# A split-precision encoder step: row chunks of 416, 416 and 256 columns, and one 512-wide matmul for two halves of x

## The chip, the cores and the metric

The kernel runs on one core of a Trainium2 chip. The metric is the device time of one launch in microseconds (us), from before the first instruction to after the last output has landed; the figure for a kernel is the median of its runs.

## The reference

One step of a two-layer streaming encoder, for 1024 prompt rows and 64 sample rows together. Each layer is a mixer and a gated feed-forward network (FFN) with a short convolution. Cut to what matters here:

```python
D_MODEL, SEQ, DEC_SEQ, DEPTH, D_FF = 1024, 1024, 64, 2, 2816
for i in range(DEPTH):
    # layer 0: differential attention || causal pooling; layer 1: windowed attention with sinks
    z = rmsnorm(h, norm_attn[i]) @ w_in            # 1024 -> 2048 (layer 0) or 1280 (layer 1)
    h = h + mixer(z) @ w_out                       # 1024 -> 1024
    up = rmsnorm(h, norm_ffn[i]) @ w_up            # 1024 -> 5632: gate and value
    c = conv_b + sum(ext[:, j:j + S] * conv_w[j] for j in range(3))   # ext: two older rows, then up
    gate, val = split(c)
    h = h + (silu(gate) * val) @ w_down            # 2816 -> 1024
y = rmsnorm(h, norm_final)
```

Everything is fp32 and must come out at nearly fp32 precision.

## The kernel before

**Layout.** Activations lie transposed: 128 channels on the partitions, the R = 1088 rows of the batch (1024 prompt, 64 sample) along the free dimension. A tensor of 1024 channels is KT = 8 such tiles, and `H` (named resid in the trace) holds the residual stream.

**Split products.** Each activation and each weight is a pair of fp32r tensors, hi and lo (`xhi`, `xlo`, `whi`, `wlo`; in the FFN `uphi`, `uplo`, `dhi`, `dlo`, `hhi`, `hlo`). ScalarE makes the hi part by a cast, VectorE the lo part by a subtraction (`split_lo`, line 1352). A product of one 128x128 weight tile with one activation tile is three matmuls: hi by hi, hi by lo, lo by hi. The text calls this a *term*. A matmul is preceded by a weight load of its own.

**Chunks.** The output of one tile of 128 channels has 1088 columns and stands in three banks of PSUM, one for each of the CHUNKS (0, 384), (384, 384), (768, 320). So a term is nine matmuls. Set s of banks (0 to 2, or 3 to 5) is written while the other is read. Two helpers issue nearly all of them: `products` (line 238) does one term over all three chunks; `by_chunk` (line 247; its matmuls have line 250 in the profile) does all terms of a tile for the first chunk, then for the second, then for the third.

**Who reads the banks.** VectorE, in a fixed order. The mixer's input tiles are multiplied by the row's norm (`scaled_by_row`, line 351) or go into `uT` (line 1414). Up tiles go through `extend` (lines 1602 to 1607) into a buffer with room for the older rows; ScalarE and VectorE then apply the three taps (`taps`, lines 1615 and 1618). Down tiles and output-projection tiles are added into `H` (`down`, line 1681; `add_residual`, line 1535).

**The FFN loop.** Per layer there are NB = 11 blocks; block 0 starts the pipeline, the others are alike. In block i TensorE does an up tile (gate), then `down(i)`, eight down tiles of two terms each that alternate between the two sets of banks, then three more up tiles of eight terms each. VectorE's order around `down` is: end the previous value tile (extend, taps, gate, lo part of h), lo part of a weight tile, extend of the gate tile, evacuation of down tile 0, two taps, evacuation of down tiles 1 and 2, lo part of a weight tile, evacuation of tiles 3 to 7. TensorE waits before down tile k for the evacuation of down tile k - 2, or, for tiles 0 and 1, for the extend that frees the set.

**Around the loop.** A stage starts with the norm's row factors: TensorE spreads them over the partitions in three pieces in the middle of the stage's second tile (`norm_bcast_after`), VectorE copies them (`rB`), and only then evacuates that stage's first two tiles. The FFN's last value tile (`last_value`, line 2321) is read in two parts, cut at the third chunk. In layer 1 the last eight down tiles are done chunk by chunk (`down_last_chunks`, line 2270), to let the output leave early.

Of the kernel before, what the change touches and what calls it, by code (L numbers as in the profile page):

```python
# [48 lines left out]
CHUNKS = [(0, 384), (384, 384), (768, 320)]  # L49
# [10 lines left out]
def build(nc, io):  # L60
    ctx = ExitStack()
    with ctx:
# [24 lines left out]
        def region_x(tag, off):  # L87

            return at(f"xhi{tag}", off, [P, KT, R], F32R), at(f"xlo{tag}", off + KT * R * 4, [P, KT, R], F32R)
# [38 lines left out]
        class FfnBuffers:  # L128
            def __init__(self, tag, off, h_at, up_at):
                self.hhi = at(f"hhi{tag}", off + h_at, [P, 2, R], F32R)  # L130
                self.hlo = at(f"hlo{tag}", off + h_at + 8704, [P, 2, R], F32R)
# [33 lines left out]
        yN = at("yN", R0, [P, RT, D])  # L165

# [78 lines left out]
        def by_chunk(s, terms, after=None):  # L245

            for c, (a, width) in enumerate(CHUNKS):
                for k, (wh, wl, xh, xl) in enumerate(terms):
                    for n, (w, x) in enumerate(((wh, xh), (wh, xl), (wl, xh))):
                        last = nc.tensor.matmul(PS[:, 3 * s + c, 0:width], w, x[:, a:a + width],  # L250
                                                start=(k == 0 and n == 0), stop=(k == len(terms) - 1 and n == 2))
                    if after:
                        after(c * len(terms) + k)
            return last

        made = {}

        def S(name):

            if name not in made:  # L260
# [5 lines left out]
        LAYER_COUNT = {"in_raw0": 128, "in_raw1": 128, "in_hi": 16, "in_lo": 16, "in_mm": 16, "in_ev": 16,  # L266
                       "in_rope": 8, "in_rz": 8, "in_sw": 8, "op_raw0": 64, "op_raw1": 64, "op_hi": 8, "op_lo": 8, "op_mm": 8, "pq_raw0": 64, "pq_raw1": 64, "pq_hi": KT, "pq_lo": KT, "pq_mm": 3 * KT, "pq_ev": 3 * KT,
# [80 lines left out]
        def scaled_by_row(s, dst, off=0):  # L348
# [2258 lines left out]
```

## Time and profile before

| | |
|---|---|
| median of 3 runs | 2410.93 us (2410.16 to 2411.07) |
| profiled execution | 2413.16 us, of which the program's span is 2411.0 us |
| TensorE busy | 2353.1 us of the span (98%) |
| TensorE weight loads busy | 2274.3 us (94%) |
| VectorE busy | 1375.4 us (57%) |
| ScalarE busy | 805.6 us (33%) |
| granted TensorE clock, mean | 0.991 of full speed |

Times in the rows are microseconds from the start of the span. A busy time is a union of intervals that overlap: a matmul's recorded length (some 330 ns here) holds its way through the array, and the next one starts long before it ends. What a matmul costs is therefore read from one start to the next. "Waits" are told by the engine's idle time before an instruction and by what ended it.

### The profile page before, as it was taken

To read this page: it belongs to the slowest core of one execution; us is meant where nothing else is said; L and a number is where in the kernel's file an instruction comes from. 1 tells how busy PE (TensorE), PEld (TensorE's weight loads), DVE (VectorE), ACT (ScalarE), POOL (GpSimd) and SP (SyncE) were. 2 spreads that over 40 slices of the span, in tenths; PEclk is the share of its full clock that TensorE was granted. 3 is DMA by queue.
4 is the path that set the end of the run, shared out by engine and by line. 5 is a ranking of instruction groups with operands and counts; after the bars stand their busy time and mean duration, and the time that the engine had idled before them with its cause. 6 is when DMAs were issued, how large, how long until landed. Compare 5 with 4: busy or idle time off the path is not lost.

```text
span 2411.0 us, 36418 instructions
## 1 busy us (share of the span) xinstructions
PE 2353.1 (98%) x15001; PEld 2274.3 (94%) x15001; DVE 1375.4 (57%) x1943; ACT 805.6 (33%) x1432; POOL 218.3 (9%) x145
## 2 busy tenths in 40 slices
PE   8998898999999999999999999999999999999998
PEld 7998677999999999999999977999999999999997
DVE  4444666655556555555665677436555555555557
ACT  5333566422222222222235587223222212222224
POOL 3445001000000000000022044000000000000003
PEclk9999899999999999999999999999999999999999
DMA  5112100211111111111102110121111101111102
GB/s 158 54 49 69 43 10 14 71 53 53 52 35 36 51 35 52 52 45 42 35 1 67 29 31 5 50 70 53 52 35 52 52 35 52 35 35 52 52 1 76
DMA packets 108803, 111.15 MB, mean 46 GB/s; under 512 B 3448, under 2 KB 98719, under 8 KB 108716
## 3 DMA queue, kind: packets, MB, share of 16 engines
q1 hardware_dynamic: 103780, 107.47, 13.9%
q10 hardware_dynamic: 4936, 2.47, 0.4%
q8 instruction: 61, 1.00, 0.2%
q14 instruction: 26, 0.21, 0.0%
HBM read 99.98 MB, written 9.42 MB: 45 GB/s over the span
## 4 chain that ended last, share of the span: by engine, by line
PE 92%; DVE 4%; ACT 2%; issue 1%; POOL 1%; POOLq 0%; ACTq 0%; DVEq 0%
PE PS L250 75%; PE PS L241 3%; PE PS L2055 2%; PE PS L387 2%; PE PS L2494 1%; PE PS L2089 1%; PE PS L2431 1%; PE PS L2073 1%; PE PS L2270 1%; PE PS L2321 1%; DVE xlo L1353 1%; PE PS L2450 1%; PE PS L1979 1%; PE PS L2526 0%; DVE nm L1474 0%
## 5 line engine op out<-in xcount | busy, mean ns | idle before, releaser
L250 PE MATMUL PS<-xhi,uphi_f 128*128 128x384 f32 (+1 forms) x2016 | 658.8, 327 | 0.0
L250 PE MATMUL PS<-xhi,uplo_f 128*128 128x384 f32 (+1 forms) x2016 | 658.2, 326 | 0.0
L250 PE MATMUL PS<-xlo,uphi_f 128*128 128x384 f32 (+1 forms) x2016 | 657.8, 326 | 0.0
L250 PEld LDWEIGHTS PS<-xhi,uphi_f 128*128 128x128 f32 x2016 | 378.9, 188 | 0.5
L250 PEld LDWEIGHTS PS<-xlo,uphi_f 128*128 128x128 f32 x2016 | 378.8, 188 | 0.4
L250 PEld LDWEIGHTS PS<-xhi,uplo_f 128*128 128x128 f32 x2016 | 379.0, 188 | 0.0
L250 PE MATMUL PS<-hhi_f,dlo_f 128*128 128x384 f32 (+1 forms) x996 | 326.3, 328 | 0.0
L250 PE MATMUL PS<-hhi_f,dhi_f 128*128 128x384 f32 (+1 forms) x996 | 325.3, 327 | 0.8 <-issue 0.8
L250 PE MATMUL PS<-hlo_f,dhi_f 128*128 128x384 f32 (+1 forms) x996 | 325.5, 327 | 0.0
L1681 DVE TENSOR_TENSOR resid<-PS,resid 128x768 f32<-128x768 f32 x320 | 216.7, 719 | 178.4 <-PE PS L250 178.4
L250 PE MATMUL PS<-xhi,whi 128*128 128x384 f32 x744 | 245.8, 330 | 1.0 <-DVE wlo L1352 1.0
L250 PE MATMUL PS<-xhi,wlo 128*128 128x384 f32 x744 | 243.4, 327 | 0.0
L250 PE MATMUL PS<-xlo,whi 128*128 128x384 f32 x744 | 243.2, 327 | 0.0
L1087 ACT COPY edge<-ext_f 128x4 f32 (+1 forms) x86 | 17.0, 198 | 521.8 <-DVE ext_f L1607 521.8
L250 PEld LDWEIGHTS PS<-hhi_f,dhi_f 128*128 128x128 f32 x996 | 186.9, 188 | 1.3 <-issue 1.3
L250 PEld LDWEIGHTS PS<-hhi_f,dlo_f 128*128 128x128 f32 x996 | 186.9, 188 | 0.0
L250 PEld LDWEIGHTS PS<-hlo_f,dhi_f 128*128 128x128 f32 x996 | 186.8, 188 | 0.0
L1615 DVE SCALAR_TENSOR_TENSOR c_f<-ext_f,par,c_f 128x1090 f32<-128x1090 f32 x86 | 116.3, 1352 | 110.0 <-ACT c_f L797 110.0
L1602 DVE COPY ext_f<-par 128x2 f32 (+1 forms) x86 | 14.5, 169 | 231.2 <-PE PS L250 231.2
L250 PEld LDWEIGHTS PS<-xhi,whi 128*128 128x128 f32 x744 | 140.2, 188 | 2.2 <-DVE wlo L1352 1.5
L250 PEld LDWEIGHTS PS<-xlo,whi 128*128 128x128 f32 x744 | 140.1, 188 | 0.4
L250 PEld LDWEIGHTS PS<-xhi,wlo 128*128 128x128 f32 x744 | 140.2, 188 | 0.0
(353 smaller groups left out, 3441.5 us busy)
## 6 DMA issues: line engine op xcount, KB each, us to landing
graw<-in_w_up SPq DMA_DIRECT2D x22, 1024.0 KB, 5.0
vraw<-in_w_up SPq DMA_DIRECT2D x22, 1024.0 KB, 5.0
draw<-in_w_down SPq DMA_DIRECT2D x22, 1024.0 KB, 4.9
wraw<-in_w_in_even SPq DMA_DIRECT2D x16, 512.0 KB, 3.9
wraw<-in_w_in_odd SPq DMA_DIRECT2D x10, 512.0 KB, 4.1
out_y_prompt<-yN SPq DMA_DIRECT2D x8, 512.0 KB, 2.7
xnat<-in_x_prompt SPq DMA_DIRECT2D x3, 1024.0 KB, 6.3
op_raws<-in_w_out_odd SPq DMA_DIRECT2D x12, 256.0 KB, 2.9
```

The costliest lines, as they stand in the source:

```text
L241: last = nc.tensor.matmul(PS[:, 3 * s + c, 0:width], w, x[:, a:a + width], start=(k == 0 and n == 0), stop=(k == nk - 1 and n == 2))
L250: last = nc.tensor.matmul(PS[:, 3 * s + c, 0:width], w, x[:, a:a + width], start=(k == 0 and n == 0), stop=(k == len(terms) - 1 and n == 2))
L387: last = nc.tensor.matmul(PS[:, 7, 0:width], w[:, u % 2, n, :], y, start=(n == 0 and m == 0), stop=(n == HK - 1 and m == 2))
L1353: return nc.vector.scalar_tensor_tensor(out=dst, in0=src, scalar=scale, in1=hi.bitcast(F32), op0=ALU.mult, op1=ALU.subtract)
L1615: nc.vector.scalar_tensor_tensor(out=c, in0=e[:, 1:EXT - 1], scalar=par[:, 3 * l, bass.ds(col + 44, 1)], in1=c, op0=ALU.mult, op1=ALU.add) ...
L1681: last = tt(dst, src, dst, ALU.add)
L1979: last = nc.tensor.matmul(PS[:, c, 0:width], w[:, 0, k, :], x, start=(k == 0 and n == 0), stop=(k == KT - 1 and n == 2))
L2055: last[m] = nc.tensor.matmul(outs[m], qT[half, h, rows_of(t)], keys, start=True, stop=not masked)
L2073: last = nc.tensor.transpose(PS[0:w, 4 + F % 2, i * P:i * P + nq], comb[0:nq, p % 2, a:a + w], ident[0:nq, 0:nq])
L2089: last = nc.tensor.matmul(out, AT[0:w, p % 2, b * P:b * P + nq], v, start=b == 0, stop=b == n - 1)
L2270: last = nc.tensor.matmul(PS[:, y_bank(c, k), 0:w], wt[:, n, col], h[:, n, a:a + w], start=(n == 0 and m == 0), stop=(n == 1 and m == 2))
L2321: last = nc.tensor.matmul(PS[:, 3 + c, 0:width], w[:, 1, k, :], y, start=(k == 0 and n == 0), stop=(k == KT - 1 and n == 2))
```

## The change

The chunks become 416, 416 and 256 columns. x's hi and lo parts become two halves of one tensor (`xx`, in the FFN `hh`). In the third chunk the two matmuls with the hi weights become one of 512 columns: it reads the 256 columns of hi and the 256 of lo, and writes them side by side into the two halves of one bank. The third matmul, lo weights by hi x, adds 256 columns into the first half. A term is eight matmuls instead of nine. VectorE has to add the two halves: in `scaled_by_row`, in `uT`, in `extend`, in `down` and in `add_residual`, with a scratch tile (`fold_in`, `fold_t`) where the destination isn't an accumulator. Some places keep their nine matmuls, with the new widths: the pooling products, `pq_products`, `last_value`, the last input tile of layer 1 and `down_last_chunks`. Some small semaphores are merged into others, and new ones order the halves' additions.

```diff
-CHUNKS = [(0, 384), (384, 384), (768, 320)]
+CHUNKS = [(0, 416), (416, 416), (832, 256)]
...
-        def products(s, k, nk, wh, wl, xh, xl):
-
-            for c, (a, width) in enumerate(CHUNKS):
-                for n, (w, x) in enumerate(((wh, xh), (wh, xl), (wl, xh))):
-                    last = nc.tensor.matmul(PS[:, 3 * s + c, 0:width], w, x[:, a:a + width],
-                                            start=(k == 0 and n == 0), stop=(k == nk - 1 and n == 2))
+        def products(s, k, nk, wh, wl, xx):
+
+            for c, (a, width) in enumerate(CHUNKS[:2]):
+                for n, (w, i) in enumerate(((wh, 0), (wh, 1), (wl, 0))):
+                    nc.tensor.matmul(PS[:, 3 * s + c, 0:width], w, xx[:, i, a:a + width],
+                                     start=(k == 0 and n == 0), stop=(k == nk - 1 and n == 2))
+            nc.tensor.matmul(last_pair(s), wh, xx[:, :, C2:R], start=k == 0, stop=False)
+            return nc.tensor.matmul(PS[:, 3 * s + 2, 0:CL], wl, xx[:, 0, C2:R], start=False, stop=k == nk - 1)
+
+        def last_pair(s):
+
+            return PS[:, 3 * s + 2, 0:2 * CL].rearrange("p (i n) -> p i n", i=2)
+
+        def by_chunk(s, terms, after=None):
+
+            nk = len(terms)
...
+            for k, (wh, wl, xx) in enumerate(terms):
+                nc.tensor.matmul(last_pair(s), wh, xx[:, :, C2:R], start=k == 0, stop=False)
+                if after:
+                    after(2 * nk + k)
+            for k, (wh, wl, xx) in enumerate(terms):
+                last = nc.tensor.matmul(PS[:, 3 * s + 2, 0:CL], wl, xx[:, 0, C2:R], start=False, stop=k == nk - 1)
             return last
...
+        def scaled_by_row(dve, l, u, s, dst):
+
+            (main, main_dst), (_, dst_end) = pieces(s, dst)
+            one, two = sums_of(s)
+            other = fold_in if l == 0 else fold_t
...
+            nc.vector.tensor_tensor(dst_end, one, rB[:, C2:R], ALU.mult)
+            nc.vector.tensor_tensor(other[:, :], two, rB[:, C2:R], ALU.mult).then_inc(S("in_fold"), 1)
+            nc.vector.tensor_tensor(main_dst, main, pieces(s, rB)[0][1], ALU.mult)
+            reached(dve, l, "in_fold", u + 1)
+            return nc.vector.tensor_tensor(dst_end, dst_end, other[:, :], ALU.add)
...
-                def extend(s, T, count, ps):
+                def extend(s, T, count, ps, folds):
...
                     reached(dve, l, f"{t}_upmm", count)
+                    nc.vector.tensor_copy(fold_t[:, :], two).then_inc(S(f"{t}_fold"), 1)
                     nc.vector.tensor_copy(e[:, 2 + SEQ:4 + SEQ].unsqueeze(2),
                                           par[:, 3 * l + 2, :].rearrange("p (i t) -> p i t", i=2)[:, :, bass.ds(T + FT * s, 1)])
+                    reached(dve, l, f"{t}_fold", folds - 1)
+                    tt(fold_t[:, :], one, fold_t[:, :], ALU.add).then_inc(S(f"{t}_fold"), 1)
                     tt(e[:, 2:2 + C2].rearrange("p (c n) -> p c n", c=2), PS[:, 3 * ps:3 * ps + 2, 0:CW],
                        rB[:, 0:C2].rearrange("p (c n) -> p c n", c=2), ALU.mult)
-                    tt(e[:, 2 + C2:2 + SEQ], PS[:, 3 * ps + 2, 0:SEQ - C2], rB[:, C2:SEQ], ALU.mult)
-                    tt(e[:, 4 + SEQ:EXT], PS[:, 3 * ps + 2, SEQ - C2:CL], rB[:, SEQ:R], ALU.mult) \
+                    reached(dve, l, f"{t}_fold", folds)
+                    tt(e[:, 2 + C2:2 + SEQ], fold_t[:, 0:SEQ - C2], rB[:, C2:SEQ], ALU.mult)
+                    tt(e[:, 4 + SEQ:EXT], fold_t[:, SEQ - C2:CL], rB[:, SEQ:R], ALU.mult) \
                         .then_inc(S(f"{t}_{'gv'[s]}ext"), 1)
...
-                        for src, dst in pieces((k + 1) % 2, H[:, k, :]):
-                            last = tt(dst, src, dst, ALU.add)
-                        last.then_inc(S(f"{t}_dnev"), 1)
+                        (main, main_dst), (_, end) = pieces((k + 1) % 2, H[:, k, :])
+                        one, two = sums_of((k + 1) % 2)
+                        tt(end, one, end, ALU.add).then_inc(S(f"{t}_fold"), 1)
+                        tt(main_dst, main, main_dst, ALU.add)
+                        reached(dve, l, f"{t}_fold", 16 * i - 5 + k)
+                        tt(end, two, end, ALU.add).then_inc(S(f"{t}_dnev"), 1)
```

## Rows read from the trace of the kernel before

**Rows 1.** Page, busy time (share) and instructions; the chain that ended last.

```profile
PE 2353.1 (98%) x15001; PEld 2274.3 (94%) x15001; DVE 1375.4 (57%) x1943; ACT 805.6 (33%) x1432; POOL 218.3 (9%) x145
...
PE 92%; DVE 4%; ACT 2%; issue 1%; POOL 1%; POOLq 0%; ACTq 0%; DVEq 0%
```

**Rows 2.** Windows: busy time of each engine inside layer 0's FFN loop.

```profile
540.00:1180.00 640.00, 640.00 (x3880) 640.00 (x3879) 357.22 (x460) 142.60 (x153) 0.00 (x0) 1.00 0.13 44
```

**Rows 3.** Instructions of line 250: count, ns minimum/median/maximum, first and last start.

```profile
L250 PE MATMUL PS<-xhi,uphi_f x2016: 305/334/632, 489.6 to 2348.3; 128*128 128x384 f32 x122, 128*128 128x320 f32 x62
...
L250 PE MATMUL PS<-hhi_f,dhi_f x996: 306/334/414, 539.5 to 2324.6; 128*128 128x384 f32 x133, 128*128 128x320 f32 x67
...
L250 PE MATMUL PS<-xhi,whi x744: 305/334/632, 37.8 to 1581.7; 128*128 128x384 f32 x124, 128*128 128x320 f32 x62
```

**Rows 4.** Timeline of TensorE, one up tile: start, length, instruction.

```profile
1026.64 0.34 PE L250 MATMUL PS<-xhi,uphi_f 128*128 128x384 f32 x1
...
1027.71 0.33 PE L250 MATMUL PS<-xhi,uphi_f 128*128 128x384 f32 x1
...
1034.82 0.33 PE L250 MATMUL PS<-xhi,uplo_f 128*128 128x384 f32 x1
1034.99 0.31 PE L250 MATMUL PS<-xhi,uphi_f 128*128 128x320 f32 x1
...
1035.42 0.31 PE L250 MATMUL PS<-xhi,uphi_f 128*128 128x320 f32 x1
...
1038.50 0.34 PE L250 MATMUL PS<-hhi_f,dhi_f 128*128 128x384 f32 x1
```

**Rows 5.** Timeline of TensorE, attention values: twelve narrow fp32 matmuls merged.

```profile
282.76 1.50 PE L2089 MATMUL PS<-vN,AT 128*128 128x128 f32 x12
```

**Rows 6.** Timeline of VectorE around the start of `down`, same block as rows 4.

```profile
1036.85 1.22 DVE L1352 TENSOR_TENSOR uplo_f<-vraw,uphi_f 128x1024 fp32r<-128x1024 f32 x1
1038.81 0.17 DVE L1602 COPY ext_f<-par 128x2 f32 x1 [0.74 <-PE PS L250]
1038.88 0.95 DVE L1604 TENSOR_TENSOR ext_f<-PS,rB 128x768 f32<-128x768 f32 x1
1039.75 0.41 DVE L1606 TENSOR_TENSOR ext_f<-PS,rB 128x256 f32<-128x256 f32 x1
1040.08 0.21 DVE L1607 TENSOR_TENSOR ext_f<-PS,rB 128x64 f32<-128x64 f32 x1
1041.68 1.36 DVE L1681 TENSOR_TENSOR resid<-PS,resid 128x768 f32<-128x768 f32 x2 [1.38 <-PE PS L250]
1042.95 1.35 DVE L1615 SCALAR_TENSOR_TENSOR c_f<-ext_f,par,c_f 128x1090 f32<-128x1090 f32 x1
...
1045.71 1.35 DVE L1681 TENSOR_TENSOR resid<-PS,resid 128x768 f32<-128x768 f32 x2
1047.64 1.36 DVE L1681 TENSOR_TENSOR resid<-PS,resid 128x768 f32<-128x768 f32 x2 [0.58 <-PE PS L250]
```

**Rows 7.** Timeline of TensorE, same block: starts of down tiles 1 and 3.

```profile
1041.48 0.34 PE L250 MATMUL PS<-hhi_f,dhi_f 128*128 128x384 f32 x1
...
1047.44 0.34 PE L250 MATMUL PS<-hhi_f,dhi_f 128*128 128x384 f32 x1
```

**Rows 8.** Timeline of TensorE at four starts between stages.

```profile
52.27 0.44 PE L250 MATMUL PS<-xhi,whi 128*128 128x384 f32 x1 [0.53 <-DVE wlo L1352]
...
503.33 0.34 PE L250 MATMUL PS<-xhi,uphi_f 128*128 128x384 f32 x1
...
1246.23 0.44 PE L241 MATMUL PS<-hhi_f,dhi_f 128*128 128x384 f32 x1 [2.59 <-DVE hlo_f L1352]
...
1265.76 0.34 PE L250 MATMUL PS<-hhi_f,dhi_f 128*128 128x384 f32 x1
```

**Rows 9.** Timeline of VectorE just ahead of two of those starts.

```profile
502.69 0.21 DVE L1607 TENSOR_TENSOR ext_f<-PS,rB 128x64 f32<-128x64 f32 x1
...
1264.26 1.34 DVE L1535 TENSOR_TENSOR resid<-PS,resid 128x768 f32<-128x768 f32 x2
```

More of the change, by code:

```diff
@@ new lines, in last_pair @@
+        def last_pair(s):
+            return PS[:, 3 * s + 2, 0:2 * CL].rearrange("p (i n) -> p i n", i=2)
+        def by_chunk(s, terms, after=None):
+            nk = len(terms)
+            for c, (a, width) in enumerate(CHUNKS[:2]):
+                for k, (wh, wl, xx) in enumerate(terms):
+                    for n, (w, i) in enumerate(((wh, 0), (wh, 1), (wl, 0))):
+                        nc.tensor.matmul(PS[:, 3 * s + c, 0:width], w, xx[:, i, a:a + width],
+                                         start=(k == 0 and n == 0), stop=(k == nk - 1 and n == 2))
+                    if after:
+                        after(c * nk + k)
+            for k, (wh, wl, xx) in enumerate(terms):
+                nc.tensor.matmul(last_pair(s), wh, xx[:, :, C2:R], start=k == 0, stop=False)
+                if after:
+                    after(2 * nk + k)
+            for k, (wh, wl, xx) in enumerate(terms):
+                last = nc.tensor.matmul(PS[:, 3 * s + 2, 0:CL], wl, xx[:, 0, C2:R], start=False, stop=k == nk - 1)
+            return last
@@ L1531, in _, with add_residual @@
                     pq_add(PQ_TAIL + 1 + t // 4)
-            def add_residual(s, k):
-                for (src, dst) in pieces(s, H[:, bass.ds(k, 1), :].rearrange("p k r -> p (k r)")):
-                    last = tt(dst, src, dst, ALU.add)
-                last.then_inc(S("fin_h"), 1)
+            def add_residual(s, k, l, name, count):
+                (main, main_dst), (_, end) = pieces(s, H[:, bass.ds(k, 1), :].rearrange("p k r -> p (k r)"))
+                one, two = sums_of(s)
+                tt(end, one, end, ALU.add).then_inc(S(name), 1)
+                tt(main_dst, main, main_dst, ALU.add)
+                reached(dve, l, name, count)
+                tt(end, two, end, ALU.add).then_inc(S("fin_h"), 1)
             def finish_lo(k, c, x, gain):
@@ L1703, in block_ @@
                         d_lo(i)
-                    extend(1, 2 * i, 4 * i + 2, 1)
+                    extend(1, 2 * i, 4 * i + 2, 1, f0 + (4 if first else 14))
                     taps(1, 2 * i)
@@ L2009, in pool_product @@
                     pe.wait_ge(S("pm_ev"), n - 1)
-                products(n % 2, 0, 1, pwhi[:, g, :], pwlo[:, g, :],
-                         xn0[0][:, 4 + g, :], xn0[1][:, 4 + g, :]).then_inc(S("pm_mm"), 1)
-            pe.wait_ge(S("pw_lo"), 1)
+                for c, (a, width) in enumerate(CHUNKS):
+                    for m, (w, i) in enumerate(((pwhi, 0), (pwhi, 1), (pwlo, 0))):
+                        last = nc.tensor.matmul(PS[:, 3 * (n % 2) + c, 0:width], w[:, g, :], xn0[i][:, 4 + g, a:a + width],
+                                                start=m == 0, stop=m == 2)
+                last.then_inc(S("pm_mm"), 1)
+            pe.wait_ge(S("pool_w"), 18)
             reached(pe, 0, "in_ev", 15)
@@ L2504, in late_products @@
                 for n in range(HK):
-                    x = [xn1[i][:, n, a:a + width] for i in range(2)]
-                    for m, (wt, y) in enumerate(((fohi, x[0]), (fohi, x[1]), (folo, x[0]))):
-                        nc.tensor.matmul(PS[:, c, 0:width], wt[:, 0, n, :], y, start=(n == 0 and m == 0), stop=False)
+                    xx = xn1[2][:, :, n, a:a + width]
+                    if c == 2:
+                        nc.tensor.matmul(last_pair(0), fohi[:, 0, n, :], xx, start=n == 0, stop=False)
+                    else:
+                        for i in range(2):
+                            nc.tensor.matmul(PS[:, c, 0:width], fohi[:, 0, n, :], xx[:, i], start=(n == 0 and i == 0), stop=False)
+                    nc.tensor.matmul(PS[:, c, 0:width], folo[:, 0, n, :], xx[:, 0], start=False, stop=False)
             def early_scores(j):
```

128 lines of the change are left out of this document (72 added, 56 removed).

## The prediction

> **What bounds the kernel now.** I read the page first: TensorE is busy for 98% of the span and holds 92% of the chain that ended last [rows 1]. The windows then say where this is tight: in 640 us of layer 0's FFN loop TensorE has no idle time and full clock, while VectorE is busy for 357 us, 56% [rows 2]. So the loop, which both layers have, is a pure stream of matmuls. Any gain must shorten that stream, and VectorE may be late only where the reader finds it close to a matmul that waits for it.
>
> What a matmul costs is the step from one start to the next. In an up tile, 41 steps at 384 columns take 1034.82 - 1027.71 = 7.11 us, 173.4 ns each, and 21 at 320 columns 1038.50 - 1035.42 = 3.08 us, 146.7 ns each [rows 4]. The difference is 26.7 ns for 64 columns, 0.417 ns a column (2.4 GHz); both widths then leave the same remainder, 13.3 ns. That is the fixed price of a matmul with its weight load, and the change removes one matmul of nine without removing a column: 9 x 362.7 = 3264 columns before, 6 x 416 + 512 + 256 = 3264 after.
>
> **The saving.** Line 250 has (2016 + 996 + 744) / 3 = 1252 terms [rows 3]; by the loops of the code the other changed sites (the rest of `products`, the first input tile, the first output tile, the late products) have 68 more. 1320 x 13.3 ns = 17.6 us less, if 256 and 512 columns lie on the line. No row has these fp32r widths. For 256 columns the line gives 106.7 + 13.3 = 120 ns. The bound below is the step of a narrow matmul that also needs a new 128-column load: twelve take 1.50 us, or 11 steps of 111 ns with the last one's tail of 0.28 us, about its length in the array [rows 5]; above, the 146.7 ns of 320 columns [rows 4]. I take 120: the row below shows that a load fits into 111 ns, and the line's two rows agree on the remainder. For 512 columns the line gives 226.7; as its input is two pieces, it may pay the remainder twice, 240, which would undo the whole saving.
>
> The Trainium skill ("TensorE: Matmul & The Clock Gate", Back-to-back issue gap) gives an isolated matmul its columns at 2.4 GHz plus about 2.5 ns; by that the removed matmul is worth 1320 x 2.5 = 3.3 us and the change would end some 14 us higher than my sum. The trace disagrees with it here: 13.3 ns at two widths [rows 4].
>
> **Changes of width.** After a run of 320 the first six matmuls at 384 take 1.07 us instead of 6 x 173.4 = 1.04, and the first three at 320 take 0.43 instead of 0.44 [rows 4]. A run through the widths thus costs 20 ns over the line. The new order has three changes instead of two (416 to 512, to 256, to 416), and larger ones. If the cost goes by place in the run, the 284 calls of `by_chunk` and 52 of `products` cost little more: down tiles, whose 512 and 256 runs are two long, about 6 ns, up tiles about 28 (the step up twice), together 4.6 us. If it goes by the size of the step (160 and 96 columns up against 64, 256 down), 27 and 60 ns, together 13 us. Nothing more is the bound below. I take 5.
>
> **VectorE's additions.** From [rows 6]: an operation on 768 columns has its successor 0.87 us later, on 256 columns 0.33; so 0.06 us plus 1.05 ns a column, and 832 columns 0.94, 192 columns 0.26. An evacuation of a down tile goes from 0.87 + 0.40 = 1.27 to 0.33 + 0.94 + 0.33 = 1.60: +0.33. An `extend` gains a copy and an addition of 256 (0.66), 0.07 on the longer and -0.07 on the shorter multiply, and the wait of the addition for the copy: nothing, or up to what the two dependent taps show, 1045.71 - 1042.95 = 2.76 against 2 x 1.21 by the line, 0.35. I take 0.15: +0.8.
>
> In sum this is 4 x 0.8 + 8 x 0.33 = 5.8 us on a block of 4 x 11.86 + 8 x 2.98 = 71 us [rows 4, 7], and VectorE has the room. What matters is one place. Count from the first matmul of `down`, 1038.50 [rows 4]. VectorE's evacuation of tile 0 starts at 1041.68, that is at +3.18, 0.20 after TensorE has gone on to tile 1 [rows 6, 7]; the taps follow without a gap at +4.45, the evacuation of tile 1 at +7.21, and it ends 1.35 later at +8.56. TensorE's tile 3 needs that and starts at +8.94 [rows 7]. The slack is 0.38 us, and two evacuations of +0.33 stand ahead of it: the second ends at +9.23, 0.29 late. To this comes the restart, where a matmul behind a wait lasts 0.44 instead of 0.34 [rows 4, 8]: 0.4 us a block. Behind tile 3 each evacuation of 1.60 + 0.2 fits into a tile's 2.98 us again. Ten blocks in each of two layers: 20 x 0.4 = 8 us. The bound below is nothing (a tile that is some 0.05 longer, evacuations cheaper than the line), above 20 x 0.6 = 12.
>
> The extend just ahead is near too: the weight's lo part before it could hand over at about 1038.0 and is now 0.8 later, 0.1 after the time at which TensorE frees the extend; it then ends near +2.7, and tile 1 needs it at +2.98. I cost it at nothing; the cover is 0.3 us, and what goes beyond that would be paid in every block.
>
> **Starts of stages.** Here TensorE already waits for VectorE, or nearly.
> - The FFN's third tile needs the first extend, which ends at 502.90 for a matmul at 503.33 [rows 8, 9]: slack 0.43. The extend is 0.8 later, the norm's last piece 0.1 (it follows sixteen 416-wide terms), TensorE arrives 0.1 earlier: 0.6 late, twice 1.2.
> - The third input tile waits for a weight's lo part behind the first evacuation [rows 8]. That grows by 0.7 in layer 0 (`uT`, two small additions) and 0.6 in layer 1: with the norm 1.5.
> - The last down tiles of layer 0: the addition that tile 7 needs ends at 1264.26 + 1.34 = 1265.60, for 1265.76 [rows 8, 9]. Four additions of +0.33 stand in that chain, which I take as one without gaps: 1.2 late.
> - The last value tile keeps nine matmuls, but its first part now ends 16 x 3 x 13.3 ns = 0.64 us later, and TensorE already waits 2.59 us for what follows from it [rows 8]. Both layers: 1.3.
> - The output projection of layer 0 and the pooling each have one evacuation ahead of a wait: 0.9 together.
> - In the other direction, the first input tile and the first output tile wait for rows ahead of their last chunk, which is now shorter by 64 columns in each of three matmuls: 0.9 less.
>
> Together 1.2 + 1.5 + 1.2 + 1.3 + 0.9 - 0.9 = 5.2 us, 3 to 8 as the dependent waits come out.
>
> **Sum.** -17.6 + 5 + 8 + 5.2 = +0.6 us on the profiled execution, 2413.2 to 2413.8. That execution is 2.2 us above the median of the runs, 2410.9; the same difference gives 2411.5, and I say 2412. The saving on TensorE is real, and VectorE's later hand-overs give it back.
>
> **Rivals.**
> - *VectorE's cover holds.* If tile 3 finds its evacuation in time, the 8 us fall away, and with width changes at no more than 2 us the sum is -17.6 + 2 + 0 + 5.2 = -10: 2401. For it speaks that the margin is 0.29 us, made of differences of the line; against it that the chain from +3.18 to +8.56 has no idle time in which 0.67 us could go. It decides at 0.19 us for each evacuation: below that the tile is in time. With half the stall it is 2405. Chance 0.25.
> - *Width changes go by the size of the step.* 13 instead of 5 us: 2420. For it speaks that the cost appears only where the width changes; against it that it is known for one step only. It passes the slower mark where a run through the widths costs 35 ns more than now (336 runs, 12 us). Chance 0.2.
> - *The fixed price isn't saved.* The 512-wide matmul pays 13.3 ns for each of its two pieces, or 256 columns don't get below 133 ns: the 17.6 us are gone, 2429. Rows 5 speaks against the second, nothing here shows the first. The Trainium skill's 2.5 ns would come close to this case. Chance 0.1.
> - *The forecast*, saving and returns within 5 us of each other: 0.45.
>
> What a measurement of this kernel can tell from no change is about 0.2%, 4.8 us: 2406.1 to 2415.7. The first rival lies below it (0.25), the second and third above it with a part of the forecast's upper edge: 0.2 + 0.1 + 0.03; the same 0.42. The range reaches from the first rival to the second with a margin for the starts of stages, 2401 to 2423. It leaves out the third and the far edge of the first.
>
> **What the new profile would show.** Steps of 187, 227 and 120 ns inside the runs of a chunk; the sum of steps of an up tile 11.76 to 11.82 us instead of 11.86. In every block a wait of TensorE before down tile 3, with the end of the evacuation of tile 1 (the 256-column addition) as releaser, of 0.3 to 0.5 us; no wait before tile 1. TensorE's idle time before the FFN's third tile, new. VectorE's busy time up by some 140 us to 63% of the span. I am wrong if the 512-wide step is near 240, if the steps after a change of width are far above the line, or if tile 3 doesn't wait.

## The result and the profile after

The changed kernel takes 2439.95 us (median of 4 runs, 2437.23 to 2440.44), the kernel before 2411.0 us beside it: a ratio of 1.0114, 95% interval 1.010 to 1.0129, so 1.1% slower. The forecast was 2412, its range ended at 2423. The profiled execution took 2440.44 us, its span is 2438.7 us, 27.7 more than before.

The page of the changed kernel, busy time, share and instructions, and the chain that ended last (to be read against [rows 1]):

```profile
PE 2362.9 (97%) x13681; PEld 2205.5 (90%) x13681; DVE 1516.7 (62%) x2353; ACT 805.3 (33%) x1432; POOL 216.1 (9%) x145
...
PE 77%; DVE 13%; ACT 6%; issue 4%; POOL 0%; DVEq 0%; ACTq 0%; POOLq 0%
```

TensorE has 15001 - 13681 = 1320 matmuls less, and is busy for 10 us longer. VectorE's busy time grew by 141 us as expected, and its share of the chain that set the end from 4% to 13%.

The timeline of TensorE in one block of layer 0's loop: an up tile, then `down` (answers to [rows 4] and [rows 7]):

```profile
1042.02 0.54 PE L259 MATMUL PS<-xx,uphi_f 128*128 128x416 f32 x2
...
1051.11 2.02 PE L264 MATMUL PS<-xx,uphi_f 128*128 128x512 f32 x8
1052.96 1.11 PE L268 MATMUL PS<-xx,uplo_f 128*128 128x256 f32 x8
1053.91 0.54 PE L259 MATMUL PS<-hh_f,dhi_f 128*128 128x416 f32 x2
...
1056.87 0.54 PE L259 MATMUL PS<-hh_f,dhi_f 128*128 128x416 f32 x2
...
1059.83 0.54 PE L259 MATMUL PS<-hh_f,dhi_f 128*128 128x416 f32 x2
...
1063.17 0.46 PE L259 MATMUL PS<-hh_f,dhi_f 128*128 128x416 f32 x1 [0.22 <-DVE resid L1733]
```

48 steps at 416 columns take 1051.11 - 1042.02 = 9.09 us, 189.4 ns each, where the prediction's line (N/2.4 + 13.3 ns for N columns) says 186.7; eight at 512 columns take 232 ns each and eight at 256 take 118, by the unrounded starts. The up tile is 11.89 us, not 11.76 to 11.82, and so longer than the 11.86 of before, with eight matmuls less. Down tiles 0 and 1 are 2.96 us each against 2.98; tile 2 is followed by the wait that was forecast, which the 256-column addition ends: tile 2 lasts 3.34 us instead of 2.96, 0.38 more (the 0.22 in the row is idle time after the recorded end of the matmul ahead).

VectorE in the same block (answers to [rows 6]):

```profile
1054.11 0.42 DVE L1646 COPY fold_t<-PS 128x256 f32<-128x256 f32 x1
...
1056.10 0.22 DVE L1655 TENSOR_TENSOR ext_f<-fold_t,rB 128x64 f32<-128x64 f32 x1
1057.07 0.42 DVE L1730 TENSOR_TENSOR resid<-PS,resid 128x256 f32<-128x256 f32 x1 [0.74 <-PE PS L268]
1057.41 1.01 DVE L1731 TENSOR_TENSOR resid<-PS,resid 128x832 f32<-128x832 f32 x1
1058.34 0.41 DVE L1733 TENSOR_TENSOR resid<-PS,resid 128x256 f32<-128x256 f32 x1
1058.67 1.35 DVE L1663 SCALAR_TENSOR_TENSOR c_f<-ext_f,par,c_f 128x1090 f32<-128x1090 f32 x1
...
1061.43 0.42 DVE L1730 TENSOR_TENSOR resid<-PS,resid 128x256 f32<-128x256 f32 x1
...
1063.03 0.42 DVE L1730 TENSOR_TENSOR resid<-PS,resid 128x256 f32<-128x256 f32 x1
```

Counted from the first matmul of `down` (1053.91), the evacuation of tile 0 runs from +3.16 to +4.76, 1.60 us, and that of tile 1 from +7.52 to +9.12; tile 3 starts at +9.26 and would have started at 3 x 2.96 = +8.88. This step came out as worked out, to 0.1 us. The extend ends at +2.41, in time for tile 1.

What TensorE waited for in the changed kernel, by releaser: us in total, times, longest:

```profile
PE PS L2013 <- DVE kT L1468: 7.1, 3, 4.1
...
PE PS L259 <- DVE resid L1733: 3.5, 16, 0.2
...
PE PS L259 <- DVE wlo L1380: 2.9, 2, 1.5
PE PS L259 <- issue: 2.9, 2, 1.4
...
PE PS L259 <- DVE uplo_f L1380: 2.1, 2, 1.1
...
PE PS L259 <- DVE resid L1575: 1.2, 1, 1.2
```

The first row was in no forecast: three waits in the even layer's input projection, where the transposes of the rotated keys wait for VectorE. Before, the same view has one:

```profile
PE PS L1961 <- DVE kT L1432: 0.7, 1, 0.7
```

The longest of the three also costs clock. In the changed kernel TensorE is idle for 4.10 us there, and from 81.2 to 88.1 us its granted clock is half of full speed, 1.2 GHz (0.51, the last number but two of the second line):

```profile
82.63 1.97 PE L2013 MATMUL PS<-ident,kT 128*128 128x128 f32 x8 [4.10 <-DVE kT L1468]
81.20:88.10 6.90, 5.47 (x19) 5.31 (x20) 4.44 (x6) 1.07 (x2) 0.22 (x1) 0.51 0.16 45
```

The eight transposes and the next fifteen matmuls take 6.26 us, against 3.76 at full clock in experiment 3, which waits 0.7 us there: 2.5 us more. From its first matmul to the output projection, layer 0's attention half took 438.48 - 21.71 = 416.8 us against 408.1, 8.7 more, by the starts in the two timelines.

### The profile page after: what moved, and what is told of

It reads as the page before. It is cut to its first block, busy times and chain, and to the rows that moved or that the text cites. A ratio compares the mean times of both kernels' runs of the same rounds, so it can differ in the third digit from the quotient of the medians.

```text
span 2438.7 us, 34549 instructions
## 1 busy us (share of the span) xinstructions
PE 2362.9 (97%) x13681; PEld 2205.5 (90%) x13681; DVE 1516.7 (62%) x2353; ACT 805.3 (33%) x1432; POOL 216.1 (9%) x145
## 4 chain that ended last, share of the span: by engine, by line
PE 77%; DVE 13%; ACT 6%; issue 4%; POOL 0%; DVEq 0%; ACTq 0%; POOLq 0%
PE PS L259 47%; PE PS L264 9%; PE PS L268 5%; PE PS L244 2%; PE PS L415 2%; PE PS L2113 2%; PE PS L2555 1%; DVE c_f L1663 1%; ACT c_f L825 1%; ACT zs_o L825 1%; PE PS L2147 1%; ACT zs_e L900 1%; PE PS L2492 1%; PE PS L2131 1%; PE PS L2382 1%
## 5 line engine op out<-in xcount | busy, mean ns | idle before, releaser
L259 PE MATMUL PS<-xx,uphi_f 128*128 128x416 f32 x2688 | 729.1, 352 | 3.0 <-DVE uplo_f L1380 2.1
L259 PEld LDWEIGHTS PS<-xx,uphi_f 128*128 128x128 f32 x2688 | 498.8, 188 | 9.4 <-DVE uplo_f L1380 2.5
L259 PE MATMUL PS<-xx,uplo_f 128*128 128x416 f32 x1344 | 472.5, 352 | 0.0
L259 PE MATMUL PS<-hh_f,dhi_f 128*128 128x416 f32 x1328 | 362.2, 354 | 7.9 <-DVE resid L1733 3.5
L259 PE MATMUL PS<-xx,whi 128*128 128x416 f32 x992 | 271.4, 355 | 2.9 <-DVE wlo L1380 2.9
L259 PEld LDWEIGHTS PS<-xx,uplo_f 128*128 128x128 f32 x1344 | 252.8, 188 | 2.9
L259 PEld LDWEIGHTS PS<-hh_f,dhi_f 128*128 128x128 f32 x1328 | 238.0, 188 | 15.1 <-DVE resid L1733 7.7
L259 PE MATMUL PS<-hh_f,dlo_f 128*128 128x416 f32 x664 | 233.1, 351 | 0.0
L259 PEld LDWEIGHTS PS<-xx,whi 128*128 128x128 f32 x992 | 184.4, 189 | 6.2 <-DVE wlo L1380 3.3
L259 PE MATMUL PS<-xx,wlo 128*128 128x416 f32 x496 | 174.6, 352 | 0.0
L264 PEld LDWEIGHTS PS<-xx,uphi_f 128*128 128x128 f32 x672 | 126.1, 188 | 23.4
```

Source lines behind the costliest of these rows:

```text
L259: nc.tensor.matmul(PS[:, 3 * s + c, 0:width], w, xx[:, i, a:a + width], start=(k == 0 and n == 0), stop=(k == nk - 1 and n == 2))
L264: nc.tensor.matmul(last_pair(s), wh, xx[:, :, C2:R], start=k == 0, stop=False)
```

## The experiments

Each time is compared with runs of the kernel before on the same chip, so the column of differences is what is read. Most differences are known to some 4 us either way, and so is what one row gains on another.

| kernel | us | before | difference, us | ratio, 95% interval |
|---|---|---|---|---|
| changed kernel | 2439.95 | 2411.0 | +28.9 | 1.0100 to 1.0129 |
| 2: nine matmuls at 416/416/256 | 2424.04 | 2411.05 | +13.0 | 1.0043 to 1.0076 |
| 3: no additions | 2412.7 | 2411.05 | +1.7 | 0.9996 to 1.0015 |
| 4: 448/384/256 | 2436.85 | 2411.05 | +25.8 | 1.0097 to 1.0131 |
| 6: even input with nine | 2433.51 | 2410.81 | +22.7 | 1.0076 to 1.0109 |
| 7: 512/320/256 | 2427.27 | 2410.81 | +16.5 | 1.0048 to 1.0082 |
| 8: 512/320/256, pairs in the loop only | 2406.41 | 2410.81 | -4.4 | 0.9974 to 0.9993 |
| 9: down tiles 0 and 1 with nine | 2429.67 | 2410.17 | +19.5 | 1.0066 to 1.0097 |
| 10: starts of stages with nine | 2436.0 | 2410.17 | +25.8 | 1.0091 to 1.0122 |
| 11: before, with pairs in the loop | 2395.9 | 2410.17 | -14.3 | 0.9926 to 0.9954 |

**1. The step by width.** One line for each width and first column:

```
for n, (k, w, i) in enumerate(term):
    nc.tensor.matmul(PS[:, 0, 0:416], w[:, k, :], xx[:, i, k, 416:832], start=n == 0, stop=n == 47)
```

> A kernel of TensorE alone: after the load of x and of one weight, 48 fp32r matmuls in a row for each of some twenty pairs of width and first column (256 to 512 columns, first column 0, 416, 448 or 832), then 48 of the 512-wide two-piece form, then 48 of it alternating with 256. It leaves out the whole computation. Theory 'width': the step follows N/2.4 + 13.3 ns where the width is a multiple of 64 columns, and 416 columns miss the line by 2 to 4 ns also here, whatever their first column: 416 at 188 to 191 ns, 384 at 173, 448 at 200, 512 at 227, the two pieces at 227. Rival 'start': the first column decides; 416 from column 0 is on the line (186.7) and 416 or 384 from column 416 is not. Rival 'company': every width is on the line here, since what lengthens the step in the full kernel is the other engines' work.

The timeline of TensorE, first row of six of the forms: 400 columns, 416 from column 0, 416 from 416, 416 from 384, 448 from 0, 448 from 416:

```profile
101.89 0.52 PE L92 MATMUL PS<-xx,whi 128*128 128x400 f32 x2
110.53 0.53 PE L93 MATMUL PS<-xx,whi 128*128 128x416 f32 x2
119.56 0.55 PE L94 MATMUL PS<-xx,whi 128*128 128x416 f32 x2
128.68 0.54 PE L95 MATMUL PS<-xx,whi 128*128 128x416 f32 x2
...
147.04 0.57 PE L97 MATMUL PS<-xx,whi 128*128 128x448 f32 x2
156.77 0.57 PE L98 MATMUL PS<-xx,whi 128*128 128x448 f32 x2
```

Each form is 48 steps: 8.64 us at 400 columns, 180.0 ns; 9.03 at 416, 188.1; 9.12 at 416 from column 416, 190.0; 9.73 at 448, 202.7. The settled mean (after the first six steps) is on N/2.4 + 13.3 for 256, 320, 352, 384 and 400 columns (120.0, 146.7, 160.0, 173.3, 180.0), for 496 and for 512 from column 0 (220.0, 226.7) and for the two pieces (226.7). It is above it for 416 (188.4 and 190.0, line 186.7; 416 columns that begin at column 384 are on the line), 432 (195.8, line 193.3), 448 (202.8 and 203.9, line 200.0), 480 (216.6, line 213.3) and 512 from column 416 (233.4). "Company" falls, since TensorE is alone here; neither "width" (448 misses) nor "start" alone holds. The line itself, 13.3 ns at five widths and not the 2.5 of the Trainium skill ("TensorE: Matmul & The Clock Gate", Back-to-back issue gap), was right up to 400 columns, and the two pieces don't pay twice.

**2. The widths alone.**

```
-CHUNKS = [(0, 384), (384, 384), (768, 320)]
+CHUNKS = [(0, 416), (416, 416), (832, 256)]
```

(in the kernel before, with the counts of the two waits for rows that belong to it)

> The kernel before with the new chunks alone: nine matmuls a term at 416, 416 and 256 columns, no two-piece matmul and no additions on VectorE. Theory 'width': steps of 416 columns stay at about 189.4 ns and of 256 at 118.3; 6 x 189.4 + 3 x 118.3 = 1491 ns a term against 6 x 174.4 + 3 x 146.0 = 1484 now, 7 ns on some 1400 terms, 10 us slower than before: 2421, with no new wait before the third down tile and no new wait in the even input stage. Rival 'company': the 416 steps were lengthened by VectorE's added reads of PSUM, so here they are 186.7 and the time is that of before within 3 us.

13 us slower (10 to 18 by the ratio), with 416-wide steps of 189.3 ns in up tiles, as in the changed kernel. This is "width". The starts of two `down`, one block apart:

```profile
968.54 0.35 PE L250 MATMUL PS<-hhi_f,dhi_f 128*128 128x416 f32 x1
...
1040.28 0.35 PE L250 MATMUL PS<-hhi_f,dhi_f 128*128 128x416 f32 x1
```

A block of the loop takes 71.74 us, where before it took 4 x 11.86 + 8 x 2.98 = 71.28 [rows 4, 7].

**3. The additions alone.** All of VectorE's operations on the second half are left out, as here in `down`:

```
-                        reached(dve, l, f"{t}_fold", 16 * i - 5 + k)
-                        tt(end, two, end, ALU.add).then_inc(S(f"{t}_dnev"), 1)
```

> The changed kernel without VectorE's additions: the second half of the last bank is left lying, so the product of high weights and low x is missing from the last 256 columns. TensorE's stream is as in the changed kernel. Theory 'hand-overs': the waits that the change added go (third down tile 20 x 0.4, the even input stage's row transposes 6.4, starts of stages), 25 of the 29 us: 2415, and the steps of 416 columns stay at 189.4. Rival 'TensorE's own order': the waits come from the order on TensorE (the 256-wide matmuls now last, the norm's pieces later), and most of them stay: 2430 or more.

The time falls by 27 us to that of the kernel before. This is "hand-overs". The waits of the changed kernel for `kT` and for line 1733 are back to one of 0.7 us and to none. The starts of two `down`:

```profile
967.75 0.54 PE L259 MATMUL PS<-hh_f,dhi_f 128*128 128x416 f32 x2
...
1038.97 0.54 PE L259 MATMUL PS<-hh_f,dhi_f 128*128 128x416 f32 x2
```

A block takes 71.22 us: TensorE's stream, chunks and pairs together, gains 0.06 us a block on the kernel before.

**4. Other widths.** Chunks of 448, 384 and 256, the first in columns 64 to 511 of its bank.

```
-CHUNKS = [(0, 416), (416, 416), (832, 256)]
+CHUNKS = [(0, 448), (448, 384), (832, 256)]
```

> The changed kernel with chunks of 448, 384 and 256 columns; the first chunk lies in the last 448 columns of its bank, so that VectorE still moves 832 columns in one operation. Everything else is as in the changed kernel. Theory 'width' (416 is not a multiple of 64): 3 x 200.0 + 3 x 174.4 + 227 + 118 = 1468 ns a term against 1482, 13 ns on some 1400 terms, 18 us: 2422; the waits stay as they are. Rival 'wide': every width between 384 and 512 misses the line, or the cost goes with the sizes of the steps between widths: 2436 to 2442.

Only 3 us less, so "wide" holds and my theory of multiples of 64 falls. The steps say where the 18 us went: 448 columns take 202.7 ns in up tiles (line 200.0), and in down tiles the 384-wide steps behind them rose to 177.4 and the 512-wide ones to 231.3.

**5. Whole tiles on TensorE alone.** One of the forms with pairs:

```
[nc.tensor.matmul(PS[:, c, 0:w], W[:, k, :], xx[:, i, k, a:a + w], ...)
 for c, (a, w) in enumerate(((0, 416), (416, 416))) for k in range(8) for n, (W, i) in enumerate(T3)]
[nc.tensor.matmul(two, whi[:, k, :], xx[:, :, k, 832:1088], ...) for k in range(8)]
[nc.tensor.matmul(PS[:, 2, 0:256], wlo[:, k, :], xx[:, 0, k, 832:1088], ...) for k in range(8)]
```

> A kernel of TensorE alone again, now with the order of matmuls of whole tiles: four up tiles (8 terms) and then eight down tiles (2 terms) in a row, for nine matmuls at 384/384/320, 416/416/256 and 512/320/256 columns, and for the two-piece form behind chunks of 416/416, 448/384, 512/320, 320/512, 400/432 and 496/336. It leaves out the whole computation. From the single widths of the first experiment (173.3, 146.7, 120, 226.7 on the line; 416 from column 0 188.4 and from column 416 190.0; 448 202.8) an up tile is 11.84 us with 384/384/320, 11.96 with nine at 416/416/256, 11.84 with nine at 512/320/256, 11.86 with pairs at 416/416, 11.80 at 448/384, 11.73 at 512/320. Theory 'place': a step depends on the width and the first column alone, so these sums hold within 0.02 us. Rival 'history': a run's steps depend also on the run before it (the 512-wide steps in the full kernel are 231.8 in up tiles, 227.1 in down tiles), so pairs cost 0.03 to 0.1 us more a tile than these sums.

The timeline, first row of seven of the forms, each four up tiles long (nine matmuls at 384/384/320, 416/416/256 and 512/320/256, then pairs behind 416/416, 448/384, 512/320 and the start of the next):

```profile
51.81 0.51 PE L87 MATMUL PS<-xx,whi 128*128 128x384 f32 x2
99.22 0.54 PE L88 MATMUL PS<-xx,whi 128*128 128x416 f32 x2
147.06 0.63 PE L89 MATMUL PS<-xx,whi 128*128 128x512 f32 x2
194.50 0.54 PE L91 MATMUL PS<-xx,whi 128*128 128x416 f32 x2
242.05 0.57 PE L95 MATMUL PS<-xx,whi 128*128 128x448 f32 x2
289.44 0.63 PE L99 MATMUL PS<-xx,whi 128*128 128x512 f32 x2
336.53 0.46 PE L103 MATMUL PS<-xx,whi 128*128 128x320 f32 x2
```

A quarter of each difference is an up tile: 11.85 (11.86 from the second tile on), 11.96, 11.86, then 11.89, 11.85 and 11.77 us. Down tiles, by the same starts: 2.980, 2.987 and 2.980, then 2.960, 2.987 and 2.940. This is the full kernel to 0.01 us, without any other engine, and it is "history": with pairs an up tile costs 0.03 to 0.05 us more than the single widths say, nearly all of it in the 512-wide run, 232 ns behind 416 columns. Wider chunks cost an up tile 0.10 us, and the pairs give back 0.07: 9 ns a term, not 13.3.

**6. The even input projection with nine matmuls.** `by_chunk` gets a flag, and `scaled_by_row` leaves the additions out in layer 0:

```
+            if l == 0:
+                nc.vector.tensor_tensor(dst_end, one, rB[:, C2:R], ALU.mult).then_inc(S("in_fold"), 1)
+                return nc.vector.tensor_tensor(main_dst, main, pieces(s, rB)[0][1], ALU.mult)
```

> The changed kernel with the even layer's input projection back at nine matmuls a term and without additions on VectorE there, its chunks still 416/416/256. Theory 'hand-overs': the row transposes' waits (7.1 us against 0.7) go with the additions, and what stands ahead of the second and third tile shortens; the 128 terms pay the matmul again, 1.4 us: 8 us less, 2432. Rival 'order': the stage is long because its chunks are wider, whatever VectorE adds: 2438 to 2442.

22.7 us behind the kernel before instead of 28.9: 6 less, near the 8 expected, and the `kT` waits fall from 7.1 to one of 0.6 us. The trace shows the mechanism. VectorE in the changed kernel:

```profile
61.23 3.52 DVE L1463 SCALAR_TENSOR_TENSOR z_e<-z_e,cos_e 128x1088 f32<-128x1088 f32 x1 [3.43 <-ACT zs_e L900]
64.68 2.98 DVE L1465 SCALAR_TENSOR_TENSOR zs_e<-zs_e,sin_e 128x1088 f32<-128x1088 f32 x1
67.70 2.87 DVE L1468 TENSOR_TENSOR qT<-z_e,zs_e 128x1088 f32<-128x1088 f32 x1
70.66 0.42 DVE L376 TENSOR_TENSOR z_e<-PS,rB 128x256 f32<-128x256 f32 x1
```

and in the kernel before:

```profile
58.06 1.29 DVE L1427 SCALAR_TENSOR_TENSOR z_e<-z_e,cos_e 128x1088 f32<-128x1088 f32 x1 [2.86 <-ACT zs_e L872]
59.28 1.28 DVE L1429 SCALAR_TENSOR_TENSOR zs_e<-zs_e,sin_e 128x1088 f32<-128x1088 f32 x1
60.59 3.55 DVE L1432 TENSOR_TENSOR qT<-z_e,zs_e 128x1088 f32<-128x1088 f32 x1
64.43 1.36 DVE L351 TENSOR_TENSOR z_e<-PS,rB 128x768 f32<-128x768 f32 x2 [0.29 <-PE PS L250]
```

GpSimd in the changed kernel at that time:

```profile
61.05 2.57 POOL L748 TENSOR_TENSOR uT<-sumA,uT 128x1103 f32<-128x1103 f32 x1
63.69 5.73 POOL L723 TENSOR_TENSOR wraw<-wraw,par 128x1024 f32<-128x1024 f32 x2
```

`z_e` is one buffer, so evacuation, swap on ScalarE, rotation and transposes form one chain through it. With the additions ahead, the rotation starts 3.2 us later. Then all three of its operations, not only the last, fall into GpSimd's time, and two that took 1.29 and 1.28 take 3.52 and 2.98. 3.2 us become 6.2 at the next evacuation. The Trainium skill ("SBUF — State Buffer", SBUF: two separate sides) has these two engines share ports under an exclusive lock when VectorE reads two operands from SBUF and GpSimd reads it too. The rows agree: the slow operations read two such operands, and the evacuation at 64.43, which reads one from PSUM, takes its usual 1.36 while GpSimd is at work there too (63.07 to 67.88). In the changed kernel the first slow operation ends at 64.75, 1.13 us after GpSimd's first one (63.62), and the third at 70.57, 1.15 us after GpSimd's last one (69.42): about the length of such an operation alone, as if each had stood still until then.

The stage gains more than the kernel does. The first `down` starts 9.3 us earlier than in the changed kernel (542.52 against 551.79), 2.5 of them by the clock behind the `kT` wait, which stays full here. Some 3 us are lost again later: in layer 0's loop the idle time before down tile 3 is 0.33 us instead of 0.22, which costs 1.3 us in all, and 1.9 go between the two loops, where this profile has half clock in three stretches and the changed kernel's in one. Why the wait grew is open.

**7. Widths that lie on the line.** 512 and 320 columns fill a bank and the start of the next, so that 832 columns are still one operation:

```
+CHUNKS = [(0, 512), (512, 320), (832, 256)]
+            return PS[:, 3 * s:3 * s + 2, :].rearrange("p b n -> p (b n)")[:, 0:C2]
```

> The changed kernel with chunks of 512, 320 and 256 columns, pairs and additions everywhere as in it. The first chunk fills its bank, the second begins the next one, and VectorE moves their 832 columns in one operation. Theory 'place': both widths are on the line in the first experiment (226.7 from column 0; 146.7), so a term takes 3 x 226.7 + 3 x 146.7 + 230 + 118 = 1468 ns against 1482, 14 to 15 ns on some 1400 terms, 20 us: 2420. Rival 'history': runs of 512, 320, 512 and 256 columns disturb one another as 448 and 384 did (where the down tiles' 384-wide steps rose to 177.4): 2430 to 2440.

12 us better than the changed kernel, between the two theories. The up tiles' 512-wide steps are 228 ns, the down tiles' 230 (two of eight follow a change of width there). An up tile takes 11.77 us instead of 11.89, 15 ns a term less as expected, and a down tile 2.94 instead of 2.96, 10 ns a term. The two loops are 10.8 us shorter; outside them hardly anything of the expected gain arrives, and layer 0's first `down` starts 1.3 us later.

**8. Pairs where VectorE has cover.**

```
-                        down_tile(k, (k + 1) % 2).then_inc(S(f"{t}_dnmm"), 1)
+                        down_tile(k, (k + 1) % 2, k >= 2).then_inc(S(f"{t}_dnmm"), 1)
```

and no pairs outside the loop, chunks 512/320/256.

> Chunks of 512, 320 and 256 columns; the two-piece matmul and its additions only in the blocks of the FFN loop, there in the up tiles and in the down tiles 2 to 7. All else has nine matmuls a term and no additions: both mixers' projections, the first block, the down tiles 0 and 1, the end. Theory: 44 terms a block save a matmul, 20 x 44 x 13.3 ns = 11.7 us, or 10 with the 512-wide steps at 230; the other runs are on the line, which before they missed by 4 ns a term (5 us less); the third down tile finds its evacuation in time: 2396 to 2400. Rival 'extend': the additions in the extend ahead of the down tiles alone make tile 3 wait, 20 x 0.2 to 0.4: 2402 to 2406. Rival 'history': the runs disturb one another and nothing is gained: 2410 or more.

Just faster than before, by 4.4 us with an interval of 2 to 6. Neither rival is the reason that it is not 2398: the loop has no wait at tile 3, and a block takes 70.70 us. Some 5 us are lost outside the loop, among them at the first norm piece, which VectorE copies 24.0 us after the FFN's first matmul instead of 21.2, since the 512-wide chunks ahead of it are longer.

**9. Down tile 3 alone** (the third in the text below). The changed kernel with the line of experiment 8 and, on VectorE:

```
+                        if k < 2:
+                            last_add.then_inc(S(f"{t}_dnev"), 1)
+                            continue
```

> The changed kernel (416/416/256, pairs and additions) with nine matmuls a term and no additions in the down tiles 0 and 1 of the FFN loop alone. Theory 'two evacuations': the wait before the third down tile comes from the evacuations of tiles 0 and 1, each 0.33 us longer; it goes, 20 x 0.38 us, and 80 terms pay the ninth matmul again (a down tile 2.987 instead of 2.960 us, 1.1 in all): 6.5 less, 2433. Rival 'extend': the longer extend just ahead makes the same tile late by itself, the wait stays at 0.2 to 0.4 us: 2436 to 2441.

The wait is gone, a block takes 1050.90 - 979.62 = 71.28 us, and the kernel is 9.4 us better, most of it from the blocks: 0.44 us in each that waited. "Two evacuations" is right; the extend alone does not make the tile late.

**10. Starts of stages.** Nine matmuls and no additions in the odd layer's input, both output projections, the first three up tiles and layer 0's last down tiles:

```
+            if l == 1:
+                nc.vector.tensor_tensor(dst_end, one, rB[:, C2:R], ALU.mult)
+                return nc.vector.tensor_tensor(main_dst, main, pieces(s, rB)[0][1], ALU.mult)
```

> The changed kernel with nine matmuls a term and no additions at the starts and ends of stages outside the even input projection: the odd layer's input, both output projections, the first three up tiles of each FFN, layer 0's last down tiles. The even input, the loop's up tiles and down tiles stay as in the changed kernel. Theory 'starts': of the 27 us that the additions cost (third experiment), 7 lie in the even input and 8 at the third down tile, so 12 are left here; some 270 terms pay the ninth matmul again, 2.5 us: 9 to 10 less, 2430. Rival 'loop': what is left lies in the loop's blocks or in none of these places, and undoing them gives nothing: 2437 or more.

3.1 us better, a third of what was expected, with an interval of about 4 us. The waits for `ext_f` of the first extends, for `uplo_f` and for line 1575 are gone, the last of them perhaps by the clock alone (see below); some 270 terms pay the ninth matmul again. With an interval as wide as the gain, this run alone doesn't show what the starts cost.

**11. The kernel before, with pairs in the loop.** The chunks of before everywhere; in the loop's up tiles and down tiles 2 to 7:

```
+PAIRED = [(0, 512), (512, 320)]
+            for c, (a, width) in enumerate(PAIRED):
```

> The kernel before with its chunks of 384, 384 and 320 columns, and 512, 320 and 256 with the two-piece matmul and its additions only in the FFN loop's up tiles and down tiles 2 to 7. The rows of the eighth experiment show a block of 70.7 us against 71.3 before, and some 5 us lost elsewhere, where its 512-wide chunks come later (the norm's and the pooled rows' pieces). Theory: the block keeps its 0.6 us, 20 x 0.6 = 12, and the starts of stages are those of before: 2399 (2397 to 2402). Rival 'history': the changes between 384 and 512 runs, or the extends' additions, take half of it: 2403 to 2406.

2395.9 us, 0.6% faster than the kernel before and the best here, a little better than the theory's 2397 to 2402. Its two starts of `down`, one block apart:

```profile
964.28 0.51 PE L265 MATMUL PS<-hh_f,dhi_f 128*128 128x384 f32 x2
...
1034.95 0.52 PE L265 MATMUL PS<-hh_f,dhi_f 128*128 128x384 f32 x2
```

70.67 us, 0.61 less than before, some 12 us over twenty blocks; the gain of 14.3 has an interval of 11 to 18 us by the ratio.

**12. Why 416 misses.**

```
for n, (k, w, i) in enumerate(term): nc.tensor.matmul(PS[0:64, 0, 0:416], w[:, k, 0:64], xx[:, i, k, 0:416], ...)
```

> TensorE alone once more, for the cause of the steps above 400 columns: 48 matmuls in a row at 384, 416 and 448 columns from column 0, in eight forms each: as in the first experiment; with weights of 64 and of 32 columns; with the same x for all; with the same weights for all; with 64 rows; into another place of the bank; into eight banks in turn. It leaves out the whole computation. Theory 'load of weights': a shorter load lowers the remainder of 13.3 ns and brings 416 and 448 (188.4 and 202.8) to the line N/2.4 + remainder; the other forms change nothing. Rival 'address of x': the pattern of four steps (183, 191, 189, 190) comes from where x begins, so with the same x for all each step is the same, and its mean another. Rival 'banks': it comes from writing one bank again and again, and eight banks in turn bring 416 to 186.7.

All eight forms at 384 columns settle at 173.3 ns. At 416 the first form, the shorter weights, the same x and the same weights all settle at 188.3 to 188.5; 64 rows, another place in the bank and eight banks in turn, which follow them, settle at 186.7, the line. At 448 the first form settles at 206.7 here and at 202.8 in the first experiment, and the others at 202.2 to 202.7, eight banks among them. None of the three theories fits. The same form, 448 columns from column 0, settled at two values; its bank and what ran before it differed between the two runs, so neither is shown as the reason. Nor is it shown for the three forms at 416, since they also came last.

## Why the prediction was wrong

The runs split the result into three terms: the chunks +13.0 (experiment 2), the pairs 1.7 - 13.0 = -11.3 (experiment 3 against 2), VectorE 28.9 - 1.7 = +27.3 (the changed kernel against 3), each known to some 4 or 5 us. The forecast had -17.6 + 5 = -12.6 us where the chunks and pairs together gave +1.7, and 8 + 5.2 = 13.2 where VectorE gave 27.3: both halves missed by 14 us, in the same direction. A block of the loop divides in the same way: 71.28 + 0.46 - 0.52 + 0.50 = 71.72 us.

- **The saving, -17.6, measured -11.3.** The removed matmul and the line up to 400 columns were right, and 256 columns and the two pieces lie on the line. Mis-sized was what comes back: behind a 416-wide run the 512-wide one has 232 ns in up tiles, so a term saves 9 ns there and 13.5 in down tiles (2.987 to 2.960 us for two).
- **Changes of width, +5, measured +13.0.** This is the first step that failed. It took for granted that a run is on the line once it is under way, and put the whole cost at the places where the width changes. The line had been read from two widths below 400, and the prediction asked of 512 and 256 whether they lie on it, but not of 416, which makes more than half of the matmuls. 416 columns miss it inside the run, by 2.5 ns in the mean over 8376 matmuls: 21 us. The 384-wide runs of before, with 174.0 ns in up tiles and 175.6 in down tiles against 173.3, already had some 8 of such a loss, which leaves 13. The rival that put 13 us on the changes had the size, by another mechanism.
- **Down tile 3, +8, right.** 0.38 us of wait in eight of a layer's ten blocks (it is missing in the first and is 0.27 in the last), and with what else the additions change 0.50 a block, 9 to 10 us.
- **Starts of stages, +5.2.** This is the second step that failed. Several of those that were named came nearly as said: third FFN tile 0.6 (0.6 forecast), third input tiles 1.9 more together (1.5), the last value tile 0.7 in layer 0 (0.64). Two were left out. The first block of each FFN passes its lateness on to a weight's lo part (1.2 us, twice) and to the first `down`, which waits 1.0 longer for the lo part of h (the rows say "issue"; VectorE's operation ends 0.2 before it). And the even input projection was counted at one wait of 0.7, because only the weight of its third tile was looked at. Its chain through `z_e` carries every addition to the key transposes: 6.4 us more of waiting and 2.5 by the clock behind it, nearly 9 by the stage's length; undone, the kernel gains 6.2.

Of layer 0's last down tiles, tile 7 was forecast to come 1.2 us late; the tile ahead of it only lasts 0.2 longer. A wait of 1.24 us stands at tile 2 instead, and it hangs on the clock. Shortly before, both kernels wait some 2.5 us for the lo part of h; behind that wait the granted clock was 0.59 in the kernel before (the first of these rows) and 1.00 in the changed one (the second; the clock is the last number but two):

```profile
1246.20:1250.40 4.20, 4.17 (x15) 4.18 (x16) 3.67 (x4) 1.34 (x2) 0.00 (x0) 0.59 0.00 0
1263.50:1266.60 3.10, 3.02 (x16) 2.85 (x16) 2.58 (x4) 1.46 (x2) 0.00 (x0) 1.00 0.02 5
1268.06 0.65 PE L259 MATMUL PS<-hh_f,dhi_f 128*128 128x416 f32 x2 [1.24 <-DVE resid L1575]
```

At full clock TensorE comes to tile 2 earlier, and waits there. The profiles with full clock at this place are those of the changed kernel and of experiments 9 and 11, and these three alone wait at tile 2; experiment 11 does so for 0.8 us without additions in these tiles. So most of that wait isn't a price of the additions: from the first of these tiles to the next layer's input the changed kernel takes 29.61 us, experiment 3 29.31.

The prediction's tests were met on one side: tile 3 waits, tile 1 doesn't, VectorE is at 62%. They failed on the other: steps of 189 and 232 instead of 187 and 227. Side by side, the profiles of the changed kernel and of experiment 3 show where VectorE's 27 us lie: 10.1 up to layer 0's output projection (0.7 of it a later start of TensorE), 5.8 from the first up tile of the two FFNs to their first `down`, 9.3 in the two loops and 2.1 in all the rest. The parts that were undone one by one, 6.2 + 9.4 + 3.1, with the ninth matmuls that they pay again (about 1.4, 1.1 and 2.5 us), come to some 24, which agrees within their intervals.

## What to carry to other kernels

A price per instruction that was read at some sizes is known at those sizes alone: before a change of size, the new size is measured by itself, in the order in which it will run. Work moved from a full engine to one with room may be paid wherever the second engine hands something back, so every hand-over is counted, above all chains through a single buffer, and the work is moved only where the slack is: here into the loop's tiles with cover, which together with chunks of 512 and 320 columns there turned 1.1% slower into 0.6% faster. A wait is a price only after a look at the clock around it: one here cost 2.5 us more than its length, and another cost next to nothing.

## What the runs showed of the hardware

The step of fp32r matmuls that each load their own weights was N/2.4 + 13.3 ns, to 0.1 ns, at 256, 320, 352, 384 and 400 columns, and at 416 to 480 columns a run settled 0 to 6.7 ns above it. The same form could settle at two values: 448 columns from column 0 at 202.8 or 206.7. At 416 columns, shorter weights, the same x or the same weights changed nothing (188.3 to 188.5). What ran before matters at least for the two-piece runs, eight long in up tiles: 232 ns a step behind 416 columns, 231 behind 384 (experiment 4) and 230 behind 320 (experiment 7), against 226.7 by themselves. What decides is open. An operation of VectorE on 1088 columns in SBUF took 1.3 us alone and 2.9 to 3.5 us while GpSimd was at work, so being late by 3 us cost another 3. During and after an idle time of 4.10 us TensorE's granted clock was 0.51 for 6.9 us; after one of some 2.5 us it was 0.59 in one profile and 1.00 in another.
